# Second feed-forward matrix of a two-block transformer: each of the seven products is added into every output block that needs it

### What is the reference?

```python
def hybrid_layer(h, pos, ...):
    ...
    h = h + jnp.concatenate([o_gla, o_swa], axis=-1) @ w_out
    f = rmsnorm(h, norm_ff_w)
    return h + jnp.square(jax.nn.relu(f @ w_ff1)) @ w_ff2      # w_ff1: 1024 x 4096, w_ff2: 4096 x 1024

def second_block(x, ..., final_norm_w):
    ...
    return rmsnorm(h, final_norm_w)[:, N_META:]                 # x * rsqrt(mean(x^2) + 1e-5) * w
```

### What was edited?

In each chunk, products 1, 5, 6, 4, 7, 2 and 3 (in this order) are kept in accumulators {6, 2, 4}, {6}, {6, 4}, {4}, {7}, {2} and {3}, 12 additions of 128 x 512 more for a chunk; accumulators 1 and 5 are gone. The residuals that blocks 4 and 2 begin with are therefore waited for at product 0 (before: at products 3 and 5). Of the whole-block sums before the end, four remain: 4 += 7 in iteration 21, 7 += the late residual in iteration 23, 7 += 6 and 3 += 6 in iteration 24. Product 25 is added straight into rows 4 to 7. For rows 0 to 3, ScalarE takes the squares of the first half behind product 26 and those of the second half behind product 27.

```diff
--- before.py
+++ after.py
@@ -239,11 +239,11 @@
     WS_hi = [A_hi[:, 0:4, half1]] + [at(f"ws_hi{u}", [P, 4, HALF], f32r, off=region + o * KB)[:, :, :] for u, o in ((1, 8), (2, 64))]
     R_AT = (108, 40, 24, 80, 120)
     QUARTER = [at(f"w2_quarter{u}", [P, 4, HALF], off=region + o * KB) for u, o in enumerate(R_AT)]
-    ACC = {1: AF[:, 0:4, half0], 5: PA[:, 0:4, half0], 6: AF[:, 4:8, half0], 4: PA[:, 4:8, half0],
+    ACC = {6: AF[:, 4:8, half0], 4: PA[:, 4:8, half0],
            7: AF[:, 4:8, half1], 2: PA[:, 4:8, half1], 3: at("acc3", [P, 4, HALF], off=nb_at)[:, :, :]}
     Y_AT = [region + (R_AT[s] + 4 * u) * KB for s in (4, 0, 2, 3) for u in range(2)]
     Y = [at(f"y{t}", [P, DM], off=Y_AT[t]) for t in range(TT)]
-    YQ = at("y_squared", [P, DM], off=region)
+    YQ = AF[:, 0:2, half0]
     GF = at("gf", [P, DM], off=region + 88 * KB)
 
     ctx = ExitStack()
@@ -777,6 +777,7 @@
         F0 = NPROJ - 1
         FORMS = {"a11": 0, "s1": 1, "s2": 2, "a22": 3, "s3": 4, "a12": 5, "s4": 6}
         PRODUCT_OF = (1, 5, 6, 4, 7, 2, 3)
+        KEPT_IN = {1: (6, 2, 4), 5: (6,), 6: (6, 4), 4: (4,), 7: (7,), 2: (2,), 3: (3,)}
         LAST_ROWS = (4, 5, 6, 7, 0, 1, 2, 3)
         HID0, HSUM0 = 32 + 4 * (F0 - 23), 32
 
@@ -1820,11 +1821,21 @@
                 if g < 26:
                     weight_hi(g + 2)
             for v, t in enumerate(LAST_ROWS):
-                st = stats[:, t:t + 1]
-                act.wait_ge(y_ready, v + 1)
-                act.activation(YQ[:, :], Y[t][:, :], ACT.Square, accum_out=st)
+                st, first = stats[:, t:t + 1], stats[:, 32 + t:33 + t]
+                if v == 4:
+                    for u in range(4):
+                        act.wait_ge(kept[u], K0 + 27)
+                        act.activation(YQ[:, 0, :], Y[u][:, 0:HALF], ACT.Square, accum_out=stats[:, 32 + u:33 + u])
+                        act.drain()
+                        act.activation(stats[:, 32 + u:33 + u], stats[:, 32 + u:33 + u], ACT.Identity, scale=1.0 / DM, bias=1e-5)
+                if v < 4:
+                    act.wait_ge(kept[v], K0 + 26)
+                    act.activation(YQ, Y[t][:, :].rearrange("p (a c) -> p a c", a=2), ACT.Square, accum_out=st)
+                else:
+                    act.wait_ge(y_ready, v - 3)
+                    act.activation(YQ[:, 1, :], Y[t][:, HALF:DM], ACT.Square, accum_out=st)
                 act.drain()
-                act.activation(st, st, ACT.Ln, scale=1.0 / DM, bias=1e-5)
+                act.activation(st, st, ACT.Ln, scale=1.0 / DM, bias=1e-5 if v < 4 else first)
                 act.drain()
                 act.activation(st, st, ACT.Exp, scale=-0.5).then_inc(fin_rstd, 1)
 
@@ -2602,29 +2613,39 @@
             dve.wait_ge(*v_kept(LASTF))
             with_product(LASTF, 3, 6, out_ap(LASTF, 3)).then_inc(by_dve, 1)
 
-            def keep_product(g):
+            def keep_tile(g, t):
                 c, o = divmod(g, 7)
                 p_ = PRODUCT_OF[o]
-                if c == 0 and p_ in (2, 3, 4):
-                    dve.wait_ge(*{2: (xb_in[0], 144), 3: (xb_in[1], 144), 4: (late_gain, 48)}[p_])
+                b = bank[4 * ((g + 1) % 2) + t]
+                dve.wait_ge(gp_done, G0 + 4 * g + t + 1)
+                if g == 25:
+                    dve.tensor_tensor(Y[4 + t][:, 0:HALF], b, ACC[4][:, t, :], ALU.add)
+                    dve.tensor_tensor(Y[4 + t][:, HALF:DM], b, ACC[7][:, t, :], ALU.add).then_inc(kept[t], 1)
+                elif g == 26:
+                    dve.tensor_tensor(Y[t][:, 0:HALF], b, ACC[2][:, t, :], ALU.add).then_inc(kept[t], 1)
+                elif g == 27:
+                    dve.tensor_tensor(Y[t][:, HALF:DM], b, ACC[3][:, t, :], ALU.add).then_inc(y_ready, 1)
+                else:
+                    for d in KEPT_IN[p_]:
+                        a = ACC[d][:, t, :]
+                        if c == 0 and (p_, d) in ((1, 6), (7, 7)):
+                            last = dve.tensor_copy(a, b)
+                        elif p_ == 4:
+                            last = dve.tensor_tensor(a, a, b, ALU.subtract)
+                        else:
+                            last = dve.tensor_tensor(a, b, a, ALU.add)
+                    last.then_inc(kept[t], 1)
+
+            def keep_product(g):
+                if g == 0:
+                    dve.wait_ge(late_gain, 48)
+                    dve.wait_ge(xb_in[0], 144)
+                elif g == 6:
+                    dve.wait_ge(xb_in[1], 144)
+                if g % 7 in (1, 2, 3) or g == 25:
+                    dve.drain()
                 for t in range(4):
-                    a, b = ACC[p_][:, t, :], bank[4 * ((g + 1) % 2) + t]
-                    dve.wait_ge(gp_done, G0 + 4 * g + t + 1)
-                    if g >= 26:
-                        h = slice((g - 26) * HALF, (g - 25) * HALF)
-                        last = dve.tensor_tensor(Y[t][:, h], b, a, ALU.add)
-                    elif p_ == 4:
-                        last = dve.tensor_tensor(a, a, b, ALU.subtract)
-                    elif c == 0 and p_ in (1, 5, 6, 7):
-                        last = dve.tensor_copy(a, b)
-                    else:
-                        last = dve.tensor_tensor(a, b, a, ALU.add)
-                    if g == 27:
-                        last.then_inc(y_ready, 1)
-                        if t:
-                            final_scale(3 + t)
-                    else:
-                        last.then_inc(kept[t], 1)
+                    keep_tile(g, t)
 
             def final_scale(v):
                 t = LAST_ROWS[v]
@@ -2634,38 +2655,34 @@
             def gather(d, s):
                 dve.tensor_tensor(ACC[d], ACC[d], ACC[s], ALU.add)
 
-            for g in range(28):
+            for g in range(27):
                 weight_sum(g + 2)
-                if g < 27:
-                    weight_lo(g + 1)
-                    hidden_lo(g + 1)
+                weight_lo(g + 1)
+                hidden_lo(g + 1)
                 if g == 0:
                     hidden_sums(LASTF)
                 else:
                     keep_product(g - 1)
-                if g == 23:
+                if g == 21:
                     dve.drain()
-                    gather(2, 1)
+                    gather(4, 7)
+                elif g == 23:
+                    dve.wait_ge(meta_in, 32)
+                    dve.tensor_tensor(ACC[7], ACC[7], QUARTER[1][:, :, :], ALU.add)
                 elif g == 24:
-                    dve.wait_ge(meta_in, 32)
-                    dve.drain()
-                    gather(6, 1)
-                    gather(3, 5)
-                    dve.drain()
-                    gather(3, 6)
-                    dve.tensor_tensor(ACC[5], ACC[5], QUARTER[1][:, :, :], ALU.add)
-                elif g == 26:
                     dve.drain()
                     gather(7, 6)
-                    dve.drain()
-                    for t in range(4):
-                        dve.tensor_tensor(Y[4 + t][:, 0:HALF], ACC[4][:, t, :], ACC[7][:, t, :], ALU.add)
-                        dve.tensor_tensor(Y[4 + t][:, HALF:DM], ACC[5][:, t, :], ACC[7][:, t, :], ALU.add).then_inc(y_ready, 1)
-                elif g == 27:
-                    dve.wait_ge(own_gain, 32)
-                    for v in range(4):
-                        final_scale(v)
-            keep_product(27)
+                    gather(3, 6)
+            dve.wait_ge(own_gain, 32)
+            for v in range(4):
+                final_scale(v)
+                if v < 3:
+                    keep_tile(26, v)
+            keep_tile(26, 3)
+            keep_tile(27, 0)
+            for t in range(1, 4):
+                keep_tile(27, t)
+                final_scale(3 + t)
             final_scale(7)
 
         @block.tensor
```

### Where does the old version spend its time?

How to read it: one execution, slowest core, us unless ns; L and a number is a source line. 1 busy time by engine, 2 the same in 40 slices (tenths; PEclk the granted TensorE clock), 3 DMA queues, 4 the chain that set the end, 5 groups by cost and what they waited for, 6 DMA issues and landing times.

```text
span 2499.6 us, 30785 instructions
## 1 busy us (share of the span) xinstructions
PE 2430.7 (97%) x12114; PEld 1992.4 (80%) x12114; DVE 1608.0 (64%) x2075; ACT 1103.0 (44%) x1832; POOL 213.4 (9%) x352
## 2 busy tenths in 40 slices
PE   6999999999999999999999999999999999999997
PEld 5888888888777777878888877787788888888886
DVE  7887566555666665367752655157657777778769
ACT  6665322233566675323422336234545444533333
POOL 0011111111000000100001004000001122100000
PEclk9999999999999999999999999999999999999999
DMA  4222333333231121634133410110243444673432
GB/s 141 97 102 102 101 110 106 97 110 112 100 101 52 67 85 39 242 126 177 44 101 131 135 35 18 35 35 18 85 143 112 150 147 157 235 263 142 152 135 101
DMA packets 139178, 277.52 MB, mean 111 GB/s; under 512 B 17805, under 2 KB 91210, under 8 KB 132250
## 3 DMA queue, kind: packets, MB, share of 16 engines
q1 hardware_dynamic: 109354, 175.54, 21.3%
q0 software_dynamic: 29680, 100.02, 11.3%
HBM read 195.83 MB, written 79.69 MB: 110 GB/s over the span
## 4 chain that ended last, share of the span: by engine, by line
PE 86%; DVE 6%; ACT 3%; DMA 2%; DVEq 1%; issue 1%; ACTq 1%; SPq 0%; POOL 0%
PE ps L2726 33%; PE ps L618 12%; PE ps L3395 8%; PE ps L2980 6%; PE ps L2825 6%; PE ps L2781 2%; PE ps L2799 2%; PE ps L612 2%; PE ps L3289 1%; PE ps L2810 1%; PE ps L2895 1%; PE ps L2910 1%; PE ps L3274 1%; PE ps L2965 1%; DMA hidden_raw<-hidden_forms 1%
## 5 line engine op out<-in xcount | busy, mean ns | idle before, releaser
L1936 DVE TENSOR_TENSOR proj_out<-ps,proj_out 128x512 f32<-128x512 f32 x292 | 194.7, 685 | 210.1 <-PE ps L2726 196.4
L2726 PE MATMUL ps<-a_hi,pw_hi 128*128 128x512 f32 x528 | 207.0, 392 | 0.8 <-ACT proj_out L1261 0.8
L2726 PE MATMUL ps<-a_lo,pw_hi 128*128 128x512 f32 x528 | 205.6, 389 | 0.0
L2726 PE MATMUL ps<-t_hi,pw_hi 128*128 128x512 f32 x464 | 182.2, 393 | 0.0
L2726 PE MATMUL ps<-t_lo,pw_hi 128*128 128x512 f32 x464 | 180.6, 389 | 0.0
L2726 PE MATMUL ps<-a_hi,pw_lo 128*128 128x512 f32 x352 | 137.2, 390 | 0.0
L598 DVE TENSOR_TENSOR w_lo<-w_raw,w_hi 128x2048 fp32r<-128x2048 f32 x27 | 61.8, 2288 | 89.4 <-ACT w_hi L594 84.1
L2726 PEld LDWEIGHTS ps<-a_hi,pw_hi 128*128 128x128 f32 x528 | 99.2, 188 | 21.1 <-issue 1.2
L2726 PEld LDWEIGHTS ps<-a_lo,pw_hi 128*128 128x128 f32 x528 | 99.2, 188 | 20.2
L2021 DVE TENSOR_TENSOR_SCAN c<-l,r 128x128 f32<-128x128 f32 (+7 forms) x64 | 86.7, 1355 | 41.1 <-ACT l L1383 36.6
L1875 DVE TENSOR_TENSOR pw_lo<-pw_raw,pw_hi 128x512 fp32r<-128x512 f32 x176 | 113.0, 683 | 0.1
(11 more groups left out here) (519 smaller groups left out, 6576.4 us busy)
## 6 DMA issues: line engine op xcount, KB each, us to landing
pw_raw<-in_w_in SPq DMA_DIRECT2D x30, 1024.0 KB, 5.3
hidden_raw<-hidden_forms SPq DMA_DIRECT2D x28, 1024.0 KB, 4.8
projections<-proj_out POOLq DMA_DIRECT2D x88, 256.0 KB, 3.0
w_raw<-in_w_in SPq DMA_DIRECT2D x17, 1024.0 KB, 5.3
pw_raw<-in_w_ff SPq DMA_DIRECT2D x16, 1024.0 KB, 6.9
w_quarter<-in_w_ff SPq DMA_DIRECT2D x16, 1024.0 KB, 7.1
hidden_forms<-proj_out POOLq DMA_DIRECT2D x56, 256.0 KB, 3.6
hidden_forms<-nb POOLq DMA_DIRECT2D x56, 256.0 KB, 3.4
```

The source lines that it names most:

```text
L1936: return dve.tensor_tensor(out_ap(n, j), product_bank(n, o), src, ALU.add)
L2726: last = pe.matmul(product_bank(n, o), w, a[:, k0 + k, t], start=(k == 0 and g == 0), stop=(k == 3 and g == 2))
```

### How long did it take before?

| | before |
|---|---|
| time, median of 3 (lowest to highest) | 2501.06 us (2498.85 to 2502.02) |
| profiled execution: its time, its span | 2501.39 us, 2499.6 us |
| TensorE (PE) busy | 2430.7 us, 97% |
| VectorE (DVE) busy | 1608.0 us, 64% |
| ScalarE (ACT) busy | 1103.0 us, 44% |
| chain that ended last, by engine | PE 86%, DVE 6%, ACT 3%, DMA 2% |

### What did the forecast say?

TensorE was taken to bound the stage, with VectorE's backlog of sums setting the end. The terms 10.6 + 1.4 - 6.9 = 5.1 us slower gave 2506.3 us, range 2501.5 to 2509.5.

### Faster or slower?

The kernel needs nearly the same time, 0.29% more.

| | before | after |
|---|---|---|
| time, median of 8 runs (lowest to highest) | 2501.44 us (2498.85 to 2503.27) | 2508.62 us (2506.06 to 2510.5) |
| profiled execution, span | 2499.6 us | 2505.6 us |
| VectorE (DVE) busy | 1608.0 us | 1630.1 us |
| TensorE (PE) busy | 2430.7 us | 2432.8 us |

The changed kernel takes 1.0029 times as long (95% interval 1.002 to 1.0038), 7.2 us more. The prediction was 2506.3 us, 5.1 us more.

A forecast was written before the change was run, and what follows sets the result against it.

The forecast's parts named there:

- The loads land too late and TensorE stalls at product 2: Stage start: VectorE stands until the second residual load lands, keeps the first tile at about 2211.3; TensorE stalls 8.9 us.
- Product 4 is 10.6 us late: Stage start: after the load stall and VectorE's further work, product 4 starts at 2235.2, 10.6 us late.
- the lower clock after the stall: After TensorE's stall at product 2: a lower clock fits into the wait for VectorE; perhaps a few tenths more overall.
- VectorE's load makes product 3 late: Stage start: nine more additions (5.4 us), three 2.2 us operations and one addition put product 3 at 2224.2 instead of 2213.4.
- VectorE's load in the last seven products makes TensorE stall 1.4 us more: Last seven products: 12 additions, early sums and eight additions delay VectorE's low part for product 26: 1.4 us of stall.
- VectorE is no longer behind at the end, so the tail (from the last matmul's start to the end) gives back 6.9 us: Tail: last tile added 0.4 us after the last matmul's start; last scaling at 2488.3 instead of 2495.21, giving back 6.9 us.

### Why the kernel became slower, and where the prediction was off

The main cause: product 0, the first of the stage, is now added into two blocks that begin with the residual, and these two loads are still under way. VectorE could start to keep product 0 at about 2199.8 and started at 2207.06, when the second load had landed (issued at 2196.9, 10.1 us to landing). TensorE takes turns on two sets of four banks, so product 2 could not start: an 8.0 us gap between its matmuls. With as many writes of products, but the residuals loaded aside and added later (two whole-block additions more), the kernel took 2501.11 us, 0.9997 of the kernel before (interval 0.9988 to 1.0006), against 1.0029 for the change; with the two waits alone moved in the kernel before, it took 1.0035 times as long (1.0021 to 1.0049), and TensorE's gap was 6.8 us; the other 1.2 us of the changed kernel's gap are the two more additions of 0.6 us that its first tile takes. All the rest of the change (the additions, the waits they make at other places, and the shorter end) nearly cancels: with the residuals aside the profiled execution, counted from the same VectorE instruction early in the stage, ended 0.8 us sooner than the kernel before.

Point by point:

- *The loads land too late and TensorE stalls at product 2* was right: forecast 8.9 us, measured 7.8 us (the gap of 8.0 less the usual 0.23), as the second load landed after 10.1 us, not 11.3.
- *Product 4 is 10.6 us late* was near the measured 10.3 us, but partly for another reason. The forecast said that the lower clock after the stall would fit into VectorE's delay at product 3. It didn't: the granted clock was 0.50 from about 2204.8 to 2215.0, matmuls started 0.43 us apart instead of 0.23, and this cost 2.65 us. TensorE reached product 3 at 2222.87, when VectorE had freed its first bank at 2221.7. About 1 us of the clock's cost was thus exposed, in place of the load's missing microsecond: two misses that happened to cancel, so that the near hit of this term is in part luck. The clock's two levels are 1.2 and 2.4 GHz. The Trainium skill ("TensorE: Matmul & The Clock Gate", section "Wait — 56ns, not 53.3ns?") states 426.7 ns from start to start for 512 columns at the lower one, and the trace agrees with 0.43 us; it states 215.7 ns at the higher one, where this trace has 0.227 us for matmuls that each load new weights, and the measurement decides.
- *VectorE's load makes product 3 late* was right as a mechanism and hidden here. With the load wait taken away it appears: TensorE then waited 1.60 us at product 3, because VectorE was behind with product 0, which it writes 12 times now (three blocks, four tiles each) and not four times.
- *VectorE's load in the last seven products makes TensorE stall 1.4 us more* was under-sized: from product 4 on, TensorE lost 2.3 us more than before. It waited 0.63 us at product 24 and 1.10 us at product 26, where the timeline shows steps of 1.02 and 1.49 us between matmuls for 0.23. Over the usual 0.23 us these are 0.8 and 1.3 us. The forecast had its stall at product 26, where its size was nearly right, and nothing at product 24. Without the last two whole-block sums the wait at product 26 is gone, so these sums cause it, and the wait at product 24 stays at 0.63 us. That wait comes behind product 21, the first of the last chunk, which VectorE again adds 12 times, and ends with the first addition of product 22. That is the order of events at product 3, but no run takes the wait away, so this cause is argued and not shown.
- *VectorE is no longer behind at the end, so the tail (from the last matmul's start to the end) gives back 6.9 us* is the step that failed. It gave back 5.5 us (from 13.8 us behind the last matmul's start to 8.3). VectorE entered the end late: the low part for product 26 started at 2472.41, and behind it the eight additions of product 25 began only at 2481.76, with eight scalings and the eight additions of products 26 and 27 still to come. One of the scalings also waited 1.11 us for ScalarE; most of that is the time ScalarE needs for a half row, as it began to square that half row at 2494.75, 0.3 us after VectorE had added it. The last addition came 1.84 us after the last matmul's start, not 0.4. With the last two whole-block sums (4.4 us) left out, in one execution, it came after 0.42 us and the tail was 6.9 us long, which gives back just the 6.9 us of the forecast. So the backlog of VectorE kept 1.4 us of the tail, and ScalarE's order of work did not. I had followed VectorE's backlog up to product 26 and then dropped it.

Sum (late at product 4, lost after it, won at the end): 10.3 + 2.3 - 5.5 = 7.1 us, forecast 10.6 + 1.4 - 6.9 = 5.1 us. The direction and the mechanism of the main term held; the two smaller terms, both of VectorE's backlog in the last seven products, were 0.9 and 1.4 us too kind.

How such a wait is found: the Trainium skill ("Perfetto Trace Analysis", section "Optimization Strategy") says to look for the gaps on the engine that limits and to follow the semaphores behind them. This trace agrees: TensorE's one row with 7.62 us in brackets names VectorE, VectorE's own row has 7.25 us ahead of it, and the landing of a load closes the chain.

### What carries over to other kernels?

When the target of a first addition changes, look up when that target's initial value lands, not only how many additions there are: a load that is off the path can move onto it without one instruction being added. Under a shared set of buffers a wait of the keeper becomes a wait of TensorE two products later, and taking it away shows the next limit behind it, so two causes at one place don't add. And a backlog must be followed to the very last instruction; work that is moved ahead of the end helps only as far as the engine has caught up there.

### What did the runs show of the hardware?

Three executions had a gap of 6.8 to 8.9 us between matmuls, and in all the granted clock fell to 0.50 within it and stayed there for a while after the restart, but for different times: by the 0.43 us starts until 2215.0 in the changed kernel (restart at 2209.09), until 2214.8 in the kernel before with only the waits moved (2211.04), and until 2217.9 in the changed kernel without its last two whole-block sums (2212.95), so 5.9, 3.8 and 5.0 us; in extra time 2.65, 1.6 and 2.2 us. Gaps of up to 1.98 us, as with the residuals loaded aside, left it at 1.00. The two 1 MB loads took 7.6 to 11.3 us to land in the five profiled executions, while the DMA engines were busy nearly all the time (a share of 0.84 or more in each window of 2 us, at 160 to 420 GB/s). VectorE's wait for them was 7.25, 7.30 and 8.16 us in the three executions that had it, so its size differs from one execution to the next by about a microsecond.
